# State space states turned back on GpSimd, and index scores and top-k search moved ahead of the last output, in a two-block network kernel

**Profiler page.** How to read it: one execution, slowest core, us unless ns; L and a number is a source line. 1 busy time by engine, 2 the same in 40 slices (tenths; PEclk the granted TensorE clock), 3 DMA queues, 4 the chain that set the end, 5 groups by cost and what they waited for, 6 DMA issues and landing times.

```text
span 2049.3 us, 55951 instructions
## 1 busy us (share of the span) xinstructions
PE 1836.0 (90%) x22953; PEld 1314.2 (64%) x22954; DVE 933.9 (46%) x2187; ACT 570.7 (28%) x1184; POOL 566.1 (28%) x431
## 2 busy tenths in 40 slices
PE   7999989999999997898989986666668999999998
PEld 4544466666666665654676764554547677788887
DVE  3897165555555555445344432222226995210001
ACT  2002144334343334114443432222223314210000
POOL 0000026666666662001023432222239000100000
PEclk9999989999999999999989999888888999999999
DMA  9844266889999999822069999999997356343320
GB/s 366 329 173 164 69 252 284 340 357 422 420 422 421 420 422 400 322 102 72 7 236 410 402 419 424 420 423 421 422 414 258 123 178 234 124 162 113 136 103 21
DMA packets 133956, 574.34 MB, mean 280 GB/s; under 512 B 4976, under 2 KB 10224, under 8 KB 117360
## 3 DMA queue, kind: packets, MB, share of 16 engines
q1 hardware_dynamic: 133296, 570.72, 70.5%
q10 hardware_dynamic: 576, 2.43, 0.3%
HBM read 572.08 MB, written 1.05 MB: 280 GB/s over the span
## 4 chain that ended last, share of the span: by engine, by line
PE 68%; DMA 20%; DVE 7%; issue 2%; SPq 2%; ACT 2%; DVEq 0%
PE bank L352 24%; PE bank L560 17%; DMA ring<-in_expert_w_down 16%; PE bank L532 6%; PE bank L511 6%; PE bank L984 4%; DVE b L1044 2%; PE bank L611 2%; PE bank L900 1%; ACT b L1860 1%; DMA ring<-in_conv_w_in 1%; PE bank L423 1%; DMA ring<-in_expert_w_up 1%; DMA ring<-in_attn_w_in 1%; DVE b L1666 1%
## 5 line engine op out<-in xcount | busy, mean ns | idle before, releaser
L560 PE MATMUL bank<-ring,b 128*32 128x128 f32 (+1 forms) x13600 | 528.1, 308 | 120.9 <-issue 50.3
L560 PEld LDWEIGHTS bank<-ring,b 128*32 128x32 f32 x13600 | 400.6, 115 | 304.0 <-issue 212.5
L1044 DVE TENSOR_TENSOR h_t<-h_t,bank 128x512 f32<-128x512 f32 (+1 forms) x696 | 350.8, 566 | 494.7 <-PE bank L532 494.6
L1860 ACT ACTIVATE b<-bank 128x128 f32<-128x128 f32 (+4 forms) x549 | 192.7, 377 | 1165.6 <-PE bank L352 393.7
L352 PE MATMUL bank<-h_t,ring 128*128 128x256 f32 (+1 forms) x1600 | 424.4, 428 | 3.8 <-ACT h_t L1860 2.5
L352 PEld LDWEIGHTS bank<-h_t,ring 128*128 128x128 f32 x1600 | 307.9, 193 | 114.3 <-issue 76.0
L2308 POOL TENSOR_SCALAR b<-b 128x1024 f32<-128x1024 f32 (+1 forms) x85 | 195.2, 2297 | 57.0 <-POOL b L2316 33.6
L2316 POOL TENSOR_TENSOR b<-b 128x512 f32<-128x512 f32 (+1 forms) x85 | 89.2, 1049 | 433.4 <-PE bank L532 433.4
L532 PE MATMUL bank<-b 32*128 32x512 f32 (+1 forms) x1392 | 172.0, 565 | 5.4 <-DVE h_t L1044 4.7
L2311 POOL TENSOR_TENSOR b<-b,b 128x1024 f32<-128x1024 f32 (+1 forms) x85 | 161.4, 1899 | 7.1
L1860 ACT ACT_TABLE_LOAD x109 | 139.8, 1283 | 6.7 <-DMA con<-in_consts 4.8
(11 more groups left out here) (299 smaller groups left out, 1526.8 us busy)
## 6 DMA issues: line engine op xcount, KB each, us to landing
ring<-in_expert_w_gate SPq DMA_DIRECT2D x64, 2048.0 KB, 13.2
ring<-in_expert_w_up SPq DMA_DIRECT2D x64, 2048.0 KB, 15.5
ring<-in_expert_w_down SPq DMA_DIRECT2D x64, 2048.0 KB, 15.6
ring<-in_ada_w SPq DMA_DIRECT2D x24, 2048.0 KB, 15.5
ring<-in_w_mod SPq DMA_DIRECT2D x12, 2048.0 KB, 8.6
ring<-in_w_in SPq DMA_DIRECT2D x6, 2048.0 KB, 11.2
ring<-in_w_ffn_gate SPq DMA_DIRECT2D x5, 2048.0 KB, 7.8
ring<-in_w_ffn_up SPq DMA_DIRECT2D x5, 2048.0 KB, 7.8
```

Source lines behind the costliest of these rows:

```text
L560: last = pe.matmul(b[32 * m:32 * m + 32, 0:width], lhs[:, k, :], rhs[:, k, m * width:(m + 1) * width], start=(k == 0), stop=(k == nk - 1), ...
L1044: return dv.tensor_tensor(o, a, b, op)
L1860: return ac.activation(o, i, f, **kw)
```

**Starting point.**

- time, median of 3 runs: 2045.91 us (2044.83 to 2048.2)
- profiled execution, span: 2049.3 us
- TensorE busy: 1836.0 us, 90%
- VectorE busy: 933.9 us, 46%
- ScalarE busy: 570.7 us, 28%
- GpSimd busy: 566.1 us, 28%
- HBM traffic: 280 GB/s over the span

**Task.**

```python
def s5_branch(xs, ...):                       # 32 groups of 64 complex states
    mag = jnp.exp(a_re * dt); ang = a_im * dt
    lb_re = mag * jnp.cos(ang); lb_im = mag * jnp.sin(ang)
    ...
    bu_re = jnp.einsum('blgc,gpc->blgp', xg, bb_re)
    bu_im = jnp.einsum('blgc,gpc->blgp', xg, bb_im)
    _, _, s_re, s_im = lax.associative_scan(combine, (ar, ai, bu_re, bu_im), axis=1)
    y = jnp.einsum('blgp,gcp->blgc', s_re, c_re) - jnp.einsum('blgp,gcp->blgc', s_im, c_im)
    y = y.reshape(bsz, seq, SSM_WIDTH) + d_skip * xs
    y = jax.nn.gelu(y)
    z = y @ w_glu + b_glu
    ...
def dsa_branch(q, c_kv, q_idx, k_idx, w_idx, w_uk, w_uv):
    ...
    rel = jax.nn.relu(jnp.einsum('bqhd,bkd->bqhk', qi, k_idx))
    iscore = jnp.einsum('bqhk,bqh->bqk', rel, wi)
    iscore = jnp.where(causal[None], iscore, -jnp.inf)
    _, sel = lax.top_k(iscore, topk)          # topk = 64
    ...
    xs, q, ckv, qi, ki, wi, ga, gb = split_cols(u @ w_in[layer], IN_SIZES)
    merged = jax.nn.sigmoid(ga) * y_ssm + jax.nn.sigmoid(gb) * y_att
```

**Patch.** VectorE scans in place, so that each group's scanned states stay in `turned[i % 2]`, and no longer turns them back. GpSimd does that with six operations of 1024 elements per partition, in place over the states and over the group's phase tables, with one spare tile. The read-out of a group and the two loads into the phase slots now wait for GpSimd. TensorE does the attention's transposes ahead of the third read-out, then the index scores, then the projection `in_projection(5)`, then the last read-out. VectorE does the norms ahead of the first output, the third group's output behind the fourth group's scans, and the top-k search ahead of the last output; ScalarE's order follows.

```diff
--- before.py
+++ after.py
@@ -284,6 +284,7 @@
         phases = [[v3(ring, phase_slots[i // 2] * SLOT + 2048 * (i % 2) + 1024 * j, 4, SEQ) for j in range(2)] for i in range(4)]
         turned = [v4(b3, 0, 4, 2, SEQ), v4(h_t, 2048, 4, 2, SEQ)]
         turning = v4(b3, 2048, 4, 2, SEQ)
+        turn_spare = v3(b12, 5120, 4, SEQ)
         gelu_t, wuk_t = b3[:, 5632:5888], v3(b3, 5120, 4, P)
         y_ssm = v3(b3, 4096, 4, SEQ)
         val, sig = v3(h_t, 0, KD, SEQ), v3(h_t, 2048, KD, SEQ)
@@ -838,7 +839,7 @@
                     group("v", emit)
 
             def read_out(i):
-                pe.wait_ge(sem("scan_done"), 2 * i + 2)
+                pe.wait_ge(sem("states_turned"), 2 * i + 2)
 
                 def emit(b):
                     for jj in range(4):
@@ -864,16 +865,13 @@
             read_out(1)
             state_inputs(3)
             in_projection(4)
-            read_out(2)
-            in_projection(5)
             pe.wait_ge(sem("dsa_norm"), 1)
             for t in range(2):
                 group("a", lambda b: transposes(b, [(0, misc[:, t, 0:P]), (P, ki_dup[t]), (2 * P, misc[:, t, P:2 * P]),
                                                     (3 * P, misc[:, t, 2 * P:3 * P])]))
             group("a", lambda b: transposes(b, [(P * j, pr("w_uk", j * P, P)) for j in range(4)]))
             mark("dsa_turned")
-            read_out(3)
-            n = start["after"]
+            read_out(2)
 
             def index(t):
                 for hh in range(4):
@@ -885,6 +883,9 @@
             pe.wait_ge(a_free, marks["dsa_turned"][1])
             index(0)
             index(1)
+            in_projection(5)
+            read_out(3)
+            n = start["after"]
             in_projection_last = n + 15
             channel_out(in_projection_last, "a", lambda k: U[:, k, :], KD, 512, SEQ)
 
@@ -1644,13 +1645,12 @@
                 dv.tensor_copy(xs_t[:, m, :], A_BANKS[(first + m) % 4][:, 0:SEQ]).then_inc(a_free, 1)
             dv.wait_ge(a_free, first + 4)
 
-            scan, gelu = Count(sem("scan_done")), Count(sem("y_gelu"))
+            scan, gelu = Count(sem("states_scanned")), Count(sem("y_gelu"))
 
             def run_states(i):
 
                 z = turned[i % 2]
                 cos_t, sin_t = phases[i]
-                both = lambda a: a.unsqueeze(2).broadcast_to([P, 4, 2, SEQ])
                 dv.wait_ge(sem("phase_done"), 2 * (i + 1))
                 for jj in range(4):
                     b = v3(full(), 0, 2, SEQ)
@@ -1663,14 +1663,7 @@
                 for jj in range(4):
                     m_ = mag[:, 4 * i + jj:4 * i + jj + 1].broadcast_to([P, SEQ])
                     for im in range(2):
-                        step(dv.tensor_tensor_scan(turning[:, jj, im], m_, z[:, jj, im], 0.0, ALU.mult, ALU.add))
-                done()
-                step(tt(z, turning, both(cos_t), ALU.mult))
-                step(tt(turning, turning, both(sin_t), ALU.mult))
-                done()
-                scan(tt(z[:, :, 0], z[:, :, 0], turning[:, :, 1], ALU.subtract))
-                scan(tt(z[:, :, 1], z[:, :, 1], turning[:, :, 0], ALU.add))
-                dv.wait_ge(scan.sem, scan.n)
+                        scan(dv.tensor_tensor_scan(z[:, jj, im], m_, z[:, jj, im], 0.0, ALU.mult, ALU.add))
 
             def finish_gelu(i):
                 dv.wait_ge(sem("gelu_tanh"), i + 1)
@@ -1724,14 +1717,12 @@
             run_states(0)
             run_states(1)
             dsa_variances()
-            output(0)
             run_states(2)
             dsa_norms()
+            output(0)
+            run_states(3)
             output(1)
-            run_states(3)
             output(2)
-            output(3)
-            finish_gelu(3)
             for t in range(2):
                 dv.wait_ge(a_free, marks[f"index{t}"][1])
                 nk = reach[t]
@@ -1765,6 +1756,9 @@
                 do(tt(mask[:, t, 0:nk], mask[:, t, 0:nk], work, ALU.add))
                 do(tt(mask[:, t, 0:nk], mask[:, t, 0:nk], c, ALU.mult))
                 do(dv.tensor_scalar(mask[:, t, 0:nk], mask[:, t, 0:nk], -1.0, -NEG, ALU.add, ALU.mult))
+            output(3)
+            finish_gelu(3)
+
             def take_query(h):
                 b = full()
                 taken(dv.tensor_scalar(q_lat[h % 2], b[:, 0:SEQ], SCALE, None, ALU.mult))
@@ -2191,15 +2185,12 @@
             phase(2)
             take_read_out(0)
             phase(3)
-            gate_projection(sga, 0, 4)
             ac.wait_ge(sem("kv_stats"), 1)
             act(st[:, 20:24], st[:, 16:20], ACT.Sqrt).then_inc(sem("kv_stats"), 1)
+            gate_projection(sga, 0, 4)
+            take_read_out(1)
             gelu_tanh(0)
-            take_read_out(1)
             gate_projection(sga, 4, KD)
-            gelu_tanh(1)
-            take_read_out(2)
-            gate_projection(sgb, 0, 4)
             for t in range(2):
                 b, cols = full(), slice(t * P, (t + 1) * P)
                 act(ckv_t[:, cols], b[:, 0:P], ACT.Copy)
@@ -2207,14 +2198,18 @@
                 taken(act(qi_t[:, :, cols], v3(b, 2 * P, 2, P), ACT.Copy))
             b = full()
             taken(act(wuk_t, v3(b, 0, 4, P), ACT.Copy))
-            take_read_out(3)
-            gelu_tanh(2)
-            gelu_tanh(3)
+            take_read_out(2)
+            gelu_tanh(1)
+            ac.wait_ge(sem("states_scanned"), 32)
             for t in range(2):
                 for hh in range(4):
                     b = full()
                     taken(act(relu4[t][:, hh, 0:reach[t]], b[:, 0:reach[t]], ACT.Relu, scale=SCALE))
+            gelu_tanh(2)
+            gate_projection(sgb, 0, 4)
+            take_read_out(3)
             gate_projection(sgb, 4, KD)
+            gelu_tanh(3)
             def exponential(u):
                 t = u % 2
                 p = p2[t][:, 0:reach[t]]
@@ -2343,6 +2338,18 @@
                 do(po.tensor_scalar(cos_t, sin_t, 0.25, 0.25, ALU.is_gt, ALU.subtract))
                 do(po.tensor_tensor(cos_t, sin_t, cos_t, ALU.subtract))
                 po.tensor_copy(st[:, 44 + i:45 + i], turn[:, 0:1]).then_inc(sem("phase_ready"), 1)
+            turned_back = Count(sem("states_turned"))
+            for i in range(4):
+                cos_t, sin_t = phases[i]
+                re, im = turned[i % 2][:, :, 0], turned[i % 2][:, :, 1]
+                po.wait_ge(sem("states_scanned"), 8 * (i + 1))
+                do(po.tensor_tensor(turn_spare, re, sin_t, ALU.mult))
+                do(po.tensor_tensor(re, re, cos_t, ALU.mult))
+                do(po.tensor_tensor(cos_t, im, cos_t, ALU.mult))
+                do(po.tensor_tensor(sin_t, im, sin_t, ALU.mult))
+                turned_back(po.tensor_tensor(re, re, sin_t, ALU.subtract))
+                turned_back(po.tensor_tensor(im, turn_spare, cos_t, ALU.add))
+                po.wait_ge(turned_back.sem, turned_back.n)
             po.wait_ge(sem("gate_open"), 1)
             po.tensor_tensor(val, val, sig, ALU.mult).then_inc(sem("gated_ssm"), 1)
             po.wait_ge(sem("gated_ssm"), 1)
@@ -2425,7 +2432,7 @@
                     if chunks[j] is None:
                         continue
                     if chunks[j - RING] is None:
-                        sp.wait_ge(sem("scan_done"), 8)
+                        sp.wait_ge(sem("states_turned"), 8)
                     else:
                         v, a = read_by[n - RING]
                         sp.wait_ge(v_full, v)
```

**Effect.** The edit cost 1.1% of the run time.

The kernel became slower: 2068.89 us median (2066.76 to 2072.94) against 2047.05 us of the kernel before in the same runs, a ratio of 1.0107 with a 95% interval of 1.0093 to 1.0122. That is 21.8 us lost where 8 were to be won. In the profiled executions, 2049.3 and 2064.9 us, the loss lies in one stage: from the first projection beside the scans (1577.95 before, 1575.00 after) to the first step of the attention (1697.59 before, 1714.76 after) it is 119.6 us before and 139.8 after, 20.1 us more. The spans differ by less, 15.6 us, because the kernel after entered the stage 3.0 us earlier and made up 1.6 us behind it.

What follows compares the result with a forecast made beforehand. TensorE was taken to set the pace in the state space stage, stopping only where VectorE is late. About 13 us saved less 5 for GpSimd gave net 8 us: 2038 us, range 2032 to 2048.

Steps and rivals of the forecast that it cites:

- 13 us of TensorE's waits saved: State space stage: gains at the last inputs, the last read-out and between the index scores, together about 13 us.
- 5 given back: Subtracted for GpSimd: first read-out 1 to 4 us later, perhaps 2 us of clock, about 1 us at later hand-overs.
- The wait at the last group's inputs: VectorE would be ahead there: 4.5 + 0.8 us of wait and 2.3 us of slower projection go.
- the one at the last read-out: TensorE's wait for the last group's states: 3.7 us would go there.
- the first read-out: Would start at 1606.6 to 1609.4, not 1605.4, behind GpSimd's first group; cost 1 to 4 us.
- 14.2 to 17: GpSimd's six operations a group: at least 2.36 us each, 14.2 us, up to 17 beside a busy VectorE.
- which the saved 6.9 us covers: VectorE's scans stretch beside GpSimd (6.88 us against 4.77); the 6.9 us a group saved by not turning back covers it.
- the earlier search: Would take a further 2 us of TensorE's waiting away between the two sets of index scores.
- the rival: GpSimd's strided operations take 3.7 us, four groups end at 1680, 16 us late; about 2054 us; slower given 0.13.

**Why the prediction was wrong.**

**Main cause.** The forecast was 2038 us, 8 us faster: 13 us of TensorE's waits saved, 5 given back. The change made the kernel 21.8 us slower (2068.89 against 2047.05 us) because GpSimd's instructions that read SBUF hold up VectorE's. With two SBUF inputs, or as a copy or a one-input operation, a VectorE instruction that meets one may wait for the whole of it: 2.4 us in place of 0.3 to 0.5 us, and eight scans take 8.9 us in place of 4.8. VectorE takes 68.6 us from the second group's first product to the fourth group's last scan. With GpSimd filling a tile for 14 us a group, reading nothing, and the turning back left out, it takes 45.2 us, and the same program takes 2035.11 us, 0.9928 of the kernel before; with the turning back cut to 8 of 256 positions 2032.03 us, 0.9924. So the length of GpSimd's work costs at most 3 us, which is within the noise of these two runs, and its reading 34 to 37 (by the times and by the ratios).

The Trainium skill, "SBUF — State Buffer", section "Who interferes with whom", says that VectorE with two SBUF inputs contends with a GpSimd instruction that reads SBUF and not with one that only writes it, and that the loser is blocked for the whole instruction. This case's traces agree on both: a product took 0.43 us beside fills and 2.46 beside GpSimd's products; and with GpSimd's instructions cut into four the same product takes 0.83 us and the kernel 2056.22 us.

**How it reached the end.** TensorE waited 17.3 us between its two sets of index scores. The banks are emptied by ScalarE's relu; that stood behind the second group's tanh; that stood behind VectorE's second output; and that behind the fourth group's scans. The new order is what put it there and left TensorE without a projection to do meanwhile: the new order with VectorE turning back itself costs 10 us (2058.75 against 2049.03 us), with a wait of 17.7 us at the same place. The GpSimd work in the old order costs 13.6 us (2062.65 us), there as waits of 22 us at the four read-outs. With a VectorE that neither turns back nor is held up, the new order leaves TensorE no wait of over 1.4 us in the stage (2032.03 us). No run put one projection back between the two sets of scores with all else as in the changed kernel, so how much that alone would win back is not shown.

**What was right.** The wait at the last group's inputs and the one at the last read-out did vanish. TensorE waited 4.4 us for GpSimd at the first read-out; I had said 1 to 4, so it lay just above. GpSimd took 2.35 us for an operation where VectorE was quiet or held, and up to 3.4 where it had to wait itself, 16.5 us for the first group; I had said 14.2 to 17. The gain was there to be had as well: without the turning back the new order is 12.7 us faster than the kernel before when GpSimd fills a tile for 14 us a group (2035.11 against 2047.80 us), and 17.0 us faster when it does hardly anything (2032.03 against 2049.03 us).

**The step that failed.** It was the sentence that the scans stretch while GpSimd works, "which the saved 6.9 us covers", and with it the 5 us that I took off. I had the row (6.88 us for scans that take 4.77) and took it as a stretch of scans alone, of 2 us. It was a hold by whole instructions, and every VectorE operation with two SBUF inputs is open to it. In the second group the sums ahead of the scans lost 3.2 us and the scans 4.1, in the third 2.2 and 4.1, against the kernel whose GpSimd only writes: that alone uses up about all of the 6.9 us a group. On top of it came the short operations, eleven beside GpSimd's third group and seven beside its fourth: the four norms alone lost 6.4 us. Together with the rest VectorE lost 23.4 us. I had priced the helper by its own time, and not by what it does to the engine that it relieves.

TensorE's side of the sum shows it too. The 5 us came to 11.0 at the first two read-outs alone: waits of 4.38 and 2.60 us, and 4.1 us of slower matmuls behind them. And the earlier search, which I had put down as 2 us of gain, cost 15.1 us there (17.33 against 2.25); I had not asked what TensorE does if VectorE is late.

**The other side.** The direction of the rival (2054 us, by longer GpSimd operations) was right, and its mechanism wrong: it needed GpSimd operations of 3.7 us and a delay at the last read-out; they took 2.35 to 3.4, and the last read-out didn't wait at all.

**What to carry to other kernels.**

Before work goes from VectorE to GpSimd, count the VectorE instructions that will run beside it with two SBUF inputs, or as copies and one-input operations in SBUF, and charge each one up to a whole GpSimd instruction; many small ones beside a few long ones was the costly mix here. If it must be so, cut GpSimd's instructions short, which won back 12.7 of the 21.8 us here but still left the kernel slower than before (2056.22 us), or run them beside work that reads PSUM and one SBUF operand. And where an order takes the filling work out from between two steps, ask how late the engine between them may be.

**What the runs showed of the hardware.**

- The hold comes in whole instructions, and not at every meeting: behind the third group's scans three of the four norms took 2.4 to 2.5 us and the fourth 0.34, while of the eight scans of the second group the median took 0.66 us, its usual time, and the longest 2.76.
- It works both ways: GpSimd's products take 2.35 us beside VectorE's short instructions and 3.2 to 3.4 beside its scans and the sums of 1024 elements ahead of them. Cut into four they lost more: 21.7 us a group against 16.5.
- An operation that reads a bank and one SBUF table isn't touched: 4.86 us for eight with GpSimd at work, 4.87 in the kernel before, with GpSimd idle.
- Fills of GpSimd leave two-input operations alone (0.43 us) and hold a copy or a one-input operation for one fill (0.97 to 1.1 us).
- The granted clock fell with the waits. The views of the stretch 1640 to 1700 us, before and after (engines' busy times, then the clock, DMA share and GB/s):

```profile
1640.00:1700.00 60.00, 52.57 (x480) 42.68 (x478) 53.98 (x137) 12.39 (x39) 0.00 (x0) 0.94 0.59 215
```

```profile
1640.00:1700.00 60.00, 39.75 (x198) 32.17 (x197) 57.38 (x110) 9.32 (x30) 21.50 (x9) 0.80 0.40 140
```

  0.94 against 0.80 of the full 2.4 GHz. But the two stretches hold different work, and little of the loss is the clock's: the projection behind the 17.3 us of waiting took 15.86 us, and the one at the same place in the kernel before, behind a wait of 2.25 us, 15.70; at full clock it takes 14.08.
